# Rewriting the step lists of five engines and the PSUM bank table of a hybrid decoder layer

**Trace summary.** One profiled execution on the slowest core, in us unless ns is written; L12 is line 12 of the kernel. 1 busy time (PEld: TensorE's weight loads), 2 busy tenths in 40 slices (PEclk: granted clock), 3 DMA queues, 4 the chain that ended last, 5 costly groups with the idle time before them and its releaser, 6 DMA issues.

```text
span 1912.5 us, 29925 instructions; the slowest of 8 cores (1877.5 to 1912.5 us)
## 1 busy us (share of the span) xinstructions
PE 1709.6 (89%) x9212; PEld 807.8 (42%) x9212; DVE 1456.5 (76%) x2550; ACT 1072.1 (56%) x1741; POOL 158.3 (8%) x293
## 2 busy tenths in 40 slices
PE   0987776879999999999999998989899999999895
PEld 0742333434444444444444444434444444444342
DVE  6787869648498788978978797868697878886634
ACT  6657675335464567365846576456636575555512
POOL 0022010200011001010101001100101010100000
PEclk9788997989999999999999999999999999999898
DMA  8579898999878449563667446645557457533441
GB/s 198 184 168 224 217 255 188 253 240 243 224 224 267 162 137 302 188 224 135 221 218 234 169 170 239 225 175 196 192 188 240 181 186 267 176 139 136 154 153 64
DMA packets 84665, 380.38 MB, mean 199 GB/s; under 512 B 10272, under 2 KB 22816, under 8 KB 50080
## 3 DMA queue, kind: packets, MB, share of 16 engines
q1 hardware_dynamic: 71328, 336.78, 51.3%
q0 software_dynamic: 13184, 41.70, 12.7%
HBM read 330.99 MB, written 70.25 MB: 210 GB/s over the span
## 4 chain that ended last, share of the span: by engine, by line
PE 52%; DVE 19%; DMA 10%; issue 8%; ACT 6%; POOL 4%; DVEq 1%; SPq 0%; ACTq 0%; POOLq 0%
PE bank L513 17%; PE bank L707 11%; PE bank L495 4%; PE bank L496 4%; PE bank L685 4%; PE bank L642 3%; DVE ffb L1239 2%; POOL UG L1642 2%; POOL U L1636 2%; DMA U<-UG 2%; PE bank L461 2%; DVE R__63_105 L1031 2%; DVE xc L1004 2%; PE bank L560 1%; DMA ring<-w_ff2b 1%
## 5 line engine op out<-in xcount | busy, mean ns | idle before, releaser
L513 PE MATMUL bank<-h2b,ring 128*128 128x512 bf16 x1920 | 426.6, 381 | 6.4 <-DVE B__62_104 L1022 6.3
L707 PE MATMUL bank<-ffb,ring 128*128 128x512 bf16 x1536 | 341.4, 380 | 13.1 <-DMA ring<-w_ff2a 10.7
L513 PEld LDWEIGHTS bank<-h2b,ring 128*128 128x128 bf16 x1920 | 187.7, 98 | 233.6 <-issue 12.9
L1575 ACT ACTIVATE rl<-bank 128x512 f32<-128x512 f32 x256 | 148.4, 594 | 229.0 <-DVE ffb L1239 112.8
L707 PEld LDWEIGHTS bank<-ffb,ring 128*128 128x128 bf16 x1536 | 149.5, 98 | 192.7 <-issue 16.4
L1239 DVE TENSOR_TENSOR ffb<-rl 128x512 bf16<-128x512 f32 x256 | 168.2, 687 | 56.9 <-ACT rl L1575 53.9
L1524 ACT ACTIVATE bb<-R,avec 128x512 bf16<-128x512 f32 x128 | 85.1, 713 | 111.6 <-DVE R L1179 111.6
L513 PE MATMUL bank<-hb,ring 128*128 128x512 bf16 x640 | 145.1, 384 | 0.0
L1179 DVE SCALAR_TENSOR_TENSOR R<-R,avec,bank 128x512 f32<-128x512 f32 x128 | 92.6, 744 | 41.8 <-PE bank L513 18.3
L1636 POOL DMA_DIRECT2D U<-UG x128 | 69.4, 552 | 621.3 <-ACT UG L1472 506.4
L1642 POOL DMA_DIRECT2D UG<-U x128 | 69.4, 551 | 468.5 <-ACT U L1448 464.4
(11 more groups left out here) (283 smaller groups left out, 3042.2 us busy)
## 6 DMA issues: line engine op xcount, KB each, us to landing
ring<-bf_ff1a SPq DMA_DIRECT2D x28, 1024.0 KB, 7.1
ring<-bf_ff2a SPq DMA_DIRECT2D x28, 1024.0 KB, 6.5
ring<-bf_ff1b SPq DMA_DIRECT2D x28, 1024.0 KB, 7.5
ring<-bf_ff2b SPq DMA_DIRECT2D x28, 1024.0 KB, 5.6
ring<-sc_c SPq DMA_DIRECT2D x28, 896.0 KB, 6.2
ring<-bf_in SPq DMA_DIRECT2D x21, 1024.0 KB, 5.4
xt<-xT SPq DMA_DIRECT2D x16, 1024.0 KB, 7.8
sc_z<-xt SPq DMA_DIRECT2D x8, 2048.0 KB, 7.1
```

The costliest lines, as they stand in the source:

```text
L513: ins = PE.matmul(b[:], w[:, m % 4, kt, :], rhs(kt), start=kt == 0, stop=kt == 7)
L707: ins = PE.matmul(b[:], w[:, m % 2, kt, :], ffb[:, kt, :], start=kt == 0, stop=kt == 15)
L1575: ACT.activation(rl[m % 2][:], held["f1", n, hf, m][:], AF.Relu).then_inc(S["relu"], 1)
```

**Old kernel.**

- time, median of 3 runs (lowest, highest): 1905.28 us (1901.5, 1907.4)
- profiled execution, its own time: 1913.57 us
- its span, slowest core (7): 1912.5 us
- spans of the 8 cores: 1877.5 to 1912.5 us
- PE busy: 1709.6 us, 89%
- DVE busy: 1456.5 us, 76%
- ACT busy: 1072.1 us, 56%
- mean granted TensorE clock, core 7: 0.952

**Task.**

```python
D_MODEL = 1024; BATCH = 16; SEQ = 2048; MEM_LEN = 256; D_FF = 4 * D_MODEL; CA_HEADS = 4
...
def memory_cross_attention(h, mem_n, w_q, w_k, w_v, w_o):
    bsz, seq, _ = h.shape
    mlen = mem_n.shape[1]
    q = (h @ w_q).reshape(bsz, seq, CA_HEADS, CA_HEAD_DIM)
    k = (mem_n @ w_k).reshape(bsz, mlen, CA_HEADS, CA_HEAD_DIM)
    v = (mem_n @ w_v).reshape(bsz, mlen, CA_HEADS, CA_HEAD_DIM)
    scores = jnp.einsum('bshd,bmhd->bhsm', q.astype(jnp.float32), k.astype(jnp.float32))
    probs = jax.nn.softmax(scores * (CA_HEAD_DIM ** -0.5), axis=-1)
    out = jnp.einsum('bhsm,bmhd->bshd', probs, v.astype(jnp.float32))
    out = out.reshape(bsz, seq, D_MODEL).astype(h.dtype)
    return out @ w_o
...
    h = layer_norm(x, ln_in_g, ln_in_b)
    for l in range(DEPTH):
        z = h @ w_in[l]
        u_s5 = z[..., :D_S5]
        x_lru = z[..., D_S5:D_S5 + D_LRU]
        gate_lru = z[..., D_S5 + D_LRU:]
        y_s5 = s5_mixer(u_s5, s5_a_re[l], s5_a_im[l], s5_log_dt[l], s5_b_re[l], s5_b_im[l],
                        s5_c_re[l], s5_c_im[l], s5_d[l], s5_w_glu[l], s5_b_glu[l])
        y_lru = rglru_mixer(x_lru, gate_lru, conv_w[l], conv_b[l], lru_w_a[l], lru_b_a[l],
                            lru_w_x[l], lru_b_x[l], lru_lambda[l])
        y = jnp.concatenate([rms_norm(y_s5, g_s5[l]), rms_norm(y_lru, g_lru[l])], axis=-1)
        h = layer_norm(ALPHA * h + y @ w_mix_out[l], ln1_g[l], ln1_b[l])
        mem_n = layer_norm(mem, mem_ln_g[l], mem_ln_b[l])
        ca = memory_cross_attention(h, mem_n, w_q[l], w_k[l], w_v[l], w_o[l])
        h = layer_norm(ALPHA * h + ca, ln2_g[l], ln2_b[l])
        ff = jnp.square(jax.nn.relu(h @ w_ff1[l])) @ w_ff2[l]
        h = layer_norm(ALPHA * h + ff, ln3_g[l], ln3_b[l])
    return h
```

**Modification.** All five strings of `ORDER` and the string of `BANKS` are replaced. No function, tile, instruction, transfer or semaphore value of a step is touched: each letter stands as often in each string as before, so every engine issues the same steps, in another interleaving. The new lists keep other distances in steps between the steps that feed a relay or a cast and those that read what it brings. In the middle chunks TensorE's string has, for instance, `xfffxfffffffggfyyyygg` before and `xyxfffffffffffggylyyy` after around the first relay (the first `gg` reads U4), and `gyyyylyyyygggg` before and `gyyyyyyyylyyygggg` after in front of a GLU (`gggg`, which reads the second relay). The strings of POOL and SP differ in few places.

```diff
--- before.py
+++ after.py
@@ -41,61 +41,61 @@
 
 ORDER = {
     "PE": (
-        "fssssssssssssssssssfffffsmsssffffffggggsssssmmmmmsglgssmgmmmgmmlmlmmlmmmmmmmmmmmggggmmlmgmmmmxxxxxxxxmmmmmxmmm"
-        "fxxxxxxxffxfxfmmmmxxmffmmmfffflfllxlxxxxxxggggxgyyyyyyyyyyyylgyyygygyyyyyggggyygyyyyyyyfxyxxyyxyxxxxyyyxyyyyxx"
-        "xxxxxxyyxxxxxxxyyxxxffyxfffffffffyyyyyyyyggyyyyyyylllygggyygyylggyyyyyygyyyyygggyylygyyyyxxxxxxxxyxyyyyfxxyyxx"
-        "xxxxxyfxxffxxxxxxxffxfffggggfffylyyygyyyyyyyyyyyyygylylylyggyyyyyyyyyyyylyyggggyyygyxxxxyxxxxyxyyyyfxxxxxxxyxx"
-        "xxxxxxxxxfffxfffffffggfyyyyggyyyyyyyyyyyygllyggyyllyyyyyyyygyyyylyyyyggggyyygyyxxxxxxxxyxyyyyfxxxxxxxyxxxxxxxf"
-        "xxxxffffxffffffggylylylyyyyyyyyyggylyyyggygyyyygyyyyyyyygggglyyyygyyyyxxxxyfyyxxxxyxyyyyxxxxxxxxxyxxxxxfxxxxff"
-        "ffxffffggffyyyyggyyyygyyyyyyyyyglglylylygyyyyyyggggyylyyyygyyyyyyfyyxxxxxxxxyxyyyyxxxxxxxxxyfxxfffxxxxxxxffxff"
-        "fffggggyyyygyyygyyyygyyyyylgylylylyyyyggggyyyyyygylyyyyyyxxxxxxxxyyxyyyxxxxxxxxxyxxyxxxxxxxyxyyyyyyyyyyyyyyyyy"
+        "fssssssssssssssssssfffssfffmffffsfsssssssssgggglgmmmmmmggmmmgmmmmmmlllmggggmmmmgmmmmmmmmlmmmmmxxxxxxxxmmmmmmmx"
+        "fxxxxxxxfmmmmmmmmxxxxffffffffffxxxxxxxggggxllllgygyyyyyyyyyygyylyyygyyyyggggyyygyyyyyyyxxxxyxxxxyyxyyyyyfyxyyx"
+        "xxxxxxxfxxffxxxxyyxxxfffxffggyyfffyyyyygyyyyggyyygyyllyyygyylylyygyyyyyyyyyggggyyyyygylyyyyxxxxxxxxyxyfyxyyxxx"
+        "xxxxxyfxxxxxxxxxffxffffffffyygglyyyyyyyyyyggyyyyyggyylyglglyyyyyyyyyyyyylyyggggyyygyyxxxxxxxxyxyyfxxxxxxxyxxyx"
+        "xxxxxxxxyxfffffffffffggylyyyyyyyyyyylyylyylgggyygyyyygyygyyyyyyyylyyyggggyyygyyxxxxxxxxyxyyyyfxxxxxxxyxxxxxxxx"
+        "xxxfffxffffffffggylyyyyyygggyyygyyygyyyglylylyyyyyyyyyyylyyyyyyggggyyygyxxxxyxxxxfyxyyyyxxxxxxxxxyxxxxxxxxxfff"
+        "xffffffffggyggyyyyyyyyyyyggyyyyylylylgylygyyyyyyyyygglggyyyyyyyygyxxxxxxxxfyxyyyyyxxxxxxxyxxxxxxxxxxxffffxffff"
+        "fffggylggyyyyyyyyyyyyyyyggylylgglyyyyyyggggyyyyygylyyyyyyxxxxxxxxyyxyyyxxxxxxxxxxxxxxxxxxyxyyyyyyyyyyyyyyyyyyy"
         "yyyyyyyyyyyyyyyyyyyyyyyyyyyyyyy"
     ),
     "ACT": (
-        "sffsfssfssssssssssssssssffffssffsfsmmfffsmssmfsfllffffmmmmsssssmmmsglgssgmmgmllmmlmmmlmmlmlmmlgglggmmglmmgfmmm"
-        "mxxxmxmmmfxmmmxmfxxxxfxxffxxxffxffxfxxxfxxfmmmmxxxxmffmmmflfflflfllllxllxxxxxxgxxxlyyyyyylyyyygyylyyyygggggggf"
-        "fgyyyyyyyyffyffxyyyxffxxyyyxxyxxyxxyxxxxxxxxxxxyxxxxxxxxyxfffyxzfxfffxfxffxxffllyyzyzyzzyyyyyyyyyyllyylgggglly"
-        "lylyylgyyyygglgyygylgyyfyyyxxfxxxyxxxxxyfyfxxffxffxxyxxxxxxxyzxxxxffzzffzzxxxxffxxfflxxffxxfflyylyyygyyyyyyyyy"
-        "yyglllgglllyylyyyylyyyyylyyggggygyfygfyxxxxyxxxxxxyfyfxxxxxffxxxxxxxyxxxxffzxzzxxxffffzxzxfffxxfffxxffllyyyyyy"
-        "yyyyyyyyyyglllggllllylyyygylyyyylyyyyggggygyfygfyxxxxyxxxxxxyfyfxxxxxffxxxxxxxyxxxxffzxzzxffxzzxffffxxfflxxffx"
-        "xfflyylllyyyyyyyyyyyyyygggllllglyyyylyyygggglgyyfyygyyyyfxxyffffyffxxyxxxxxxyyxxxxxxxxxxxxxxxxyzxxffzzxfxfzfzf"
-        "xxfflxxfffxxflyyyyyyyyygyyyyyyyglglllglllylyygglgygyylgyyfyygyyyfyyfyfffffyxxxxyxxxxxxyyxxxxxxxxxxxxyzxxxxffzz"
-        "fffzzxxxxffxxfllxxfxxfffyyyyygyyygyyygyyyyylglllllllggyygygygyylgylyyyyyyyxxxxyyxxxxxxyyxxxxxxxxxxxxxxxxyxxxxx"
-        "xxxyxxyzyyzzzzyyyyyyyyyyyyyyyyyyyyyyyyyyyyyyyyyyyzzzzz"
+        "ffsssfsfssssssssssssssssffffssffssffssmmfffmmfllffffsssssssssmlmmmsgmmmggmmgmmmllgglggmlgmmlmglmmmmllmmmmlmmmm"
+        "fxxmxfmxmmmmmmxfxxxxxfxxffffxxxxxxfmfmmmmmmmxxxxxxxfxfffffllffffxxxxxlllxgxxxxlyyglyylylyyyylyyyglyyylygggggff"
+        "gygyyyyyyyxxyxxyyxxyyyxyxyfxxfffyxffxyxxxxxxxxxxffxxxxffxxxyfxffxxflfxxlxxfyffyyyyyyyyyygyyygyyllylyzglzzgllyl"
+        "yyzzyylyyggyygygygylygfyylyyfxxxxyxxfxxxxyxxfffffyxxxxxxxxyxxzffxxxxzzxxzzxfxfxxfffxxffxxfffllyyylyyyyyyyyyyyy"
+        "yggllgglllylyylyyyylyyyylyyggggygyfygfyxxxxyxxxxfxxyfxxxxffxxxxxxxxfxxxxyfxxxxyxzfxfffxxfffxxffflflfzzzzyylyyy"
+        "yyyyyylylyyyylgglllgygylyyyylyyyylyyyggggygyfygfyxxxxyxxxxxxyfyfxxxxffxxxxyxxxxxxxxffzxxzzxxffffzxzxfffxxfllxx"
+        "ffffyylyyyyyygyyygyyygyyglllllllyyyylyyylyyyyyyggggygyfygfyxxxxffxffxxxxxyxxyxxxyxxxxxxxyxxxxzffxzzxxxffffzxzx"
+        "fffxxfffxxffllyyyyyyyyyyyyggyyyylllglglllyylyylyygyyggylyygyyygyfygfyxxxxffxffxyxxyxxyxxxxffxxxxyxxxxxxxxzxzzx"
+        "xfxffzfzfxxfffxxllxxffffyylyyyyyyyyyyyyyyggllgglllllyyggyggygyylygylyyyyyyxxxxyyxxxxxxyyxxxxxxxxxxxxxxxxxxxxxx"
+        "xxxxyyyzyyzzyyyyzzyyyyyyyyyyyyyyyyyyyyyyyyyyyyyyyzzzzz"
     ),
     "DVE": (
-        "sfffsfsfsfffsssmsmmmmlggggggggmgggglllmmmmmmllmmlmlmmmmllmmllggggmmlmmgllggfmmmmxxxxxmmxffmfmxxxmmxfxxfxxxxffx"
-        "xxxxmmxmmmmmmmmlllllllxlxxxxgxgxgxxxggllggggyylyylyygyylyygyygyylyylyyyyyyyggggygggyyfyyfyyfyfyffyxfyyxyfxxxxy"
-        "yyxyxxyyxyyxxxxxxxxxxxxyyyxxxyyxxyxzxxxxzzzyylyylyylyyggyygyygyygyyglyygyggggyygyllyllyyyllyylgyylyygggyylyglg"
-        "gyylyyfyxxxxffxfxyyxxxxyyyyyfxxfxfyfxxxyxxxyxxxzzzzxxxxxxxxxxlggyygyygyygyygyygyygygyygyggyylylylyllylylylyyll"
-        "yylyyyyyylylyylggggyygyggfyyfxffxyxxxxyxxxxyyyyyfxxxyxxxfxxxxxfxfzxzxxxxzxzxxxxggyygyyggyyggyygyygyylyylyygyyg"
-        "gyllllyyllyyyllylyylyyyyylyllyyyyggggyygyggfyyfyffxxxxxxyxxxxyyyyyfxxxyxxxfxxxxxfxfzxzxzxxzxxxxxxlllyyggyygyyg"
-        "yylyygyygyygyygggyyggyllylylyyllylyylyyyyygglggllyygyyggyyfyyffxfxyfffyyyfxxxxyxxxxyyyyyxxyxxxxxxxxxxzxxzzxxxz"
-        "xxxxxgggyygyygygyyggyygyygyygyygylyylylllylyllyyyllyllyygggylyygllyygyygyygfyfffyyfyfffyyxyxxxxxyxxyxxyyyyxxyx"
-        "xxxxxxxxxzzzzxxxxxxxxxxgggyygyygygyygyggyygyygyygyyllyylylyllyllyylyllgyggygyylyyglgygyylyylyyyxxxxxxyyxxxxyyy"
-        "yxxxxxxxxxxxxyyyxxxxxxyxxyxxyzzzzyyyyyyyyyyyyyyyyyyyyyyyyyyyyyyyyyyyyyyyyyyyyyyyyyyzzzz"
+        "ssffffsfsfffssssmmmmmlgggggggmgggggmmmllmmlmmlgglmlgglmmgmmmmmgllgllmmmmlmllmmmfxxmxxxmmfxffmmmmmxxxxfxxfffxxx"
+        "xxxxxxxmmmmmmmmlllxxlxxxgxgxggxxxgllglyylyygygyylyylglyylygyglyygyllyyyyyyggggyyyggyygyyfyfyffyxxyxxxxyyxyyxyx"
+        "xfyyfyyfxfyxyxxxxxxxxxxxxxyyyxxxxxxyxylylgyygyygyygygyygygyygygygygygzyylyyllylzylylyzyzyylyyllyygyyggyglyygyl"
+        "ggyyfyllyyyxfffxxxxxyxxxxyyyxxfffyfyxxxyxxxxxxxzzzxxzxxxxxxxxlyygygyygyygyygyygyygygyygggyygylylyllyllylyylyyl"
+        "lyylyyyylyylyylggggyygyggfyyfyffxxxxxxyxxxxyyyfxxxxfxxxxxxxfxyfyxyxxxxxzxxxxzzzlgggyygyygyygyylyylyylyylyylyyg"
+        "ggygyggylylyyllyylyylyyyylyylyylyggggyygyggfyyfyfxfxxxxxyxyxxxyyyyfyxxxxfxxxxxxxfxfzxxzxxxzxzxxxxlggyygyygyygy"
+        "gygyygygyygygygylyyllllyylylyyllylyylyyyyyllyylyyyyggggyygyggfffyyxxfyxxxxffxxxxfyyxxyxyxxxyyxxxxxyxfzxzxxxxzx"
+        "zxxxxggggyygyygyygyygyygyygyygyyglyylylylyllyllyyllyyllyyyylgyyggylyylyygyygyggfyyfxxffxxxxfyfxyyxxyyyxyfyxxxx"
+        "fxxxxxxxxzxzxzxxxzxxxxxlggyygygyygyygyygyygyygyygyggyyllylyllylylylyllyyggyggylyygylgygyylylyyyxxxxxxyyxxxxyyy"
+        "yxxxxxxxxxxxxxxxxxxyxxxxyyyyyzzyyzyyzyyyyyyyyyyyyyyyyyyyyyyyyyyyyyyyyyyyyyyyyyyyyyyzzzz"
     ),
     "POOL": (
-        "wwwwsmwgwwwwgwwwwwgwwwwwwwgwwwwwwwwwgggggggggggg"
+        "wwwwsmwgwwwwgwwwwwgwwwwwwwwgwwwwwwwgwggggggggggg"
     ),
     "SP": (
-        "kkksfxskmlkmkmlmwwwmwwfmxmmwwwwwkklkwkwwklkwkkkwwkkkfwkwkwwkkwwwwwwwwzzwxwwwwwwwwwwwwwlwwwwlwwwwwwfwwwzwzwxwww"
-        "wwwwwwwwwwwwwlwwwlwwwwwwwwwwfwzwwzwxwwwwwwwwwwwwwwlwwwwlwwwwwwwwwwfwzwwzwxwwwwwwwwwwwwwlwwwwwlwwwwfwwwwwwwzwwz"
-        "wxwwwwwwwwwwwwwwwlwwwlwwwfwwwwwwwwzzxwwwwwwwwwwwwwwwwwwwwwwwwwwwwwwwwwwzzwwwwwwwwwwwzz"
+        "kkksfxskmmlkkmlmwwmwmwfwxmmwwwwwwkkkwklwkklkwkwkkwkkwkwkwfwwwkwwkwwwwwwwwwwwwwwwzwwwzlwxwwwlwwwwwfwwwzzwwwxwww"
+        "wwwwwwwwwwwwwwlwwlwwwwwwwwwwfwwwwwwzzwxwwwwwwwwwwwlwwwwlwwwwwwwwwwfwzwwzwxwwwwwwwwwwwwwwwlwwlwwwwwwwwwwwfwzwwz"
+        "wxwwwwwwwwwwwwwwwlwwwwlwwwwwwwwfwwzwwzwxwwwwwwwwwwwwwwwwwwwwwwwwwwwwwwwzwzwwwwwwwwwwzz"
     ),
 }
 
 BANKS = (
-    "01234567012345670123456701234567012345670123456273405627305621730521302134675034503453210674532106745306721453"
-    "67102456371024563710245637102453712560712560716043257160432571604325716043257160432571604372516043725160742516"
-    "07423516074235160742351607423516074235160742351607423516074235160742351607423516074235160742351607423516074235"
-    "16074235607142603571603571603560427135604271356042713560427135604271356042713560427135604271356042713560427135"
-    "60427132571325761325706132547061325470613425706134257061342570613425706134257061342570613425706134257613042576"
-    "13042576130425761304256173042517304256173042561730425617304256173042561730425617304256173042561730425617304256"
-    "17342506173425061734250617342506172506731257431257431717251725170643251706432517064325170643251706432517064325"
-    "17064325170643251706432517064325170643251706432517064351720643517206435172064351720643517206435172064351720643"
-    "51720643517206435172064351720643517206435172064351720647351247351024736510247365102473651024736510247365102473"
-    "65102473651024736510247365102473651024736510247365102473651024736510247365102473651024736510247365"
+    "01234567012345670123456701234567012345670124356701243567024351672043516720435167216721046721350467230621547306"
```

(9 more changed lines are left out.)

**After the run.** New time over old: 0.983, so faster.

With the new lists the kernel takes 1877.4 us (median of 4 runs: 1870.1, 1871.0, 1883.7 and 1954.5 us). Before it took 1905.3 us (median). Some executions, whatever the kernel, show a lower granted clock on some cores and take longer, and such runs, here the one of 1954.5 us, are left out of the ratios and comparisons. The ratio is 0.983, with a 95% interval of 0.980 to 0.986: 28 us faster by the medians of all runs, 34 us with the highest left out (1871.0 us). The profiled execution took 1883.7 us, with a span of 1882.7 us on its slowest core (core 2), and TensorE is busy for 91% of it where it was 89%.

A forecast was written before the change was run, and what follows sets the result against it. TensorE was taken to bound the kernel once the start is over. 19 us given back against 9 us of new waits: 1905.3 - 19 + 9 = 1895.3 us, given as 1896 us, range 1878 to 1911.

The forecast's parts named there:

- What the relays would give back in the middle: After 600 us: 9 of the 12.4 us in front of L560 and 4 of the 13.8 us in front of L523.
- 11 against 5 steps in front of U4 in an earlier chunk: In front of L523, one earlier chunk: claimed distance from the step that ends U, part of the count of 4 us.
- 9 us of new waits: Set against the gain: DVE, busy for 80% of the steady stretch, becomes late for other readers, costing 9 us.
- The path that the prediction gave to a slower kernel: Start waits only move; middle DVE and ScalarE work bunches, some 2 us per chunk over 7: 1912 us, slower 0.18.
- can give back only time in which TensorE waits: Whole kernel: TensorE's matmuls stay the same in number and shape, so only its waiting time can be gained.
- What the start would give: First 600 us: 6 of 16.6 us back, from waits for w_ff2a (10.7 us) and behind the sc_o stores (5.9 us).
- The doubt that a longer distance moves no byte faster: At the start, DMA engines are busy for 97% from 300 to 400 us, so only 6 of 16.6 us were counted.

**Why the prediction was wrong in size, and what the cause is.**

The change was forecast to bring 9 us (1896 us, range 1878 to 1911) and brought 28 us (1877.4 us; 34 us by 1871.0 us, the median of the three lowest runs). The direction was right and the size was not. (The sum itself, 1905.3 - 19 + 9 = 1895.3 us, rounds to 1895.)

**The main cause.** TensorE bounds the kernel in the middle chunks, and there the new lists let it wait less, mostly for the two relays that carry the S5 data between the tiles U and U4 by 16 small DMAs each, and let its clock fall less often. Between the same two steps of its list, near 600 and near 1770 us, the time went from 1188.7 to 1157.8 us (medians of the six cores with complete records), 30.9 us. Of it 17.6 us are idle time (56.6 to 39.0 us), and 13.3 us are busy time on the same matmuls (1132.1 to 1118.8 us), which a higher granted clock returned. Three of the six cores of the profile before had up to 48 us of this stretch at a granted clock of 0.81, which no core after had. Against the three that had none the difference is 25.8 us (1183.6 to 1157.8 us): 18.0 us of idle time and 7.8 us of clock. From 600 to 1800 us the lower clock level was granted 7 to 12 times a core before and 3 to 7 times after. The idle time in front of the matmuls that read a relay went from 26.4 to 11.8 us, 14.6 us of those 17.6.

With only the relay waits of TensorE taken from the old lists, the kernel took 1881.5 us instead of 1904.8 us. The relays are not all of it, though. With these waits taken from both kernels, the new lists were still 17.0 us shorter over this stretch (1147.4 against 1164.4 us), more than half of the difference; which of the moved steps of VectorE and ScalarE gave that was not isolated.

**What the relays would give back in the middle: right.** The prediction took 13 us from the two relay waits (9 us from the wait for U in front of the GLU, 4 us from the one for U4). On the slowest cores after 600 us the first of these fell from 12.4 us to no row at all and the second from 13.8 to 9.4 us; over six cores the waits that a relay ended fell from 22.8 to 11.1 us, 11.7 us. One of its counts is wrong: 11 against 5 steps in front of U4 in an earlier chunk stand nowhere in the lists; from the step that ends U the fourth chunk has 11 steps in the new list and 13 in the old one.

**"9 us of new waits": this step failed.** It was argued from VectorE's load of 80% that longer relay distances must make it late for other readers. Some waits did grow: those for the attention's tiles P and ba, by 5 us together. But those in front of the matmuls that read h2b, ysq and YS fell from 16.5 to 6.2 us (six-core medians), so the idle time that is not in front of a relay's readers shrank by 3 us (30.2 to 27.2 us) instead of growing by 9. With the relay waits taken from both kernels, 10.5 of the 17.0 us that remained between them were idle time. The path that the prediction gave to a slower kernel, VectorE and ScalarE bunched behind other steps, fell with it; its sum did not come out either, as 14 us of new waits against 13 us from the relays lose 1 us, or 10 us with the 9 us on top, and not 7.

**The clock: a term that the sum lacked.** The prediction said that the change "can give back only time in which TensorE waits" and counted a wait at its own length. The trace of before shows that it can cost more: behind a gap of 5.0 us in front of the GLU, the same 16 matmuls took 6.16 us instead of 3.62 us, at a granted clock of 0.57. When 14 useless matmuls were put into each of seven such gaps and every wait was kept, the GLU took 3.61 us again on six of the eight cores, and TensorE's own work over the middle stretch shrank by 7 us (1126.6 to 1120.1 us; 12 us by all six cores). In the new lists this term is 7.8 of the 25.8 us, or 13.3 of the 30.9 us by all six cores. The Trainium skill, page "TensorE: Matmul & The Clock Gate", section "HAM oscillation — how this bites in real kernels", describes this for a kernel that waits for DMA between its tiles: the wait throttles TensorE, the next tile starts cold, and half of the throttled time is lost. The trace agrees: the GLU behind the gap lost 2.5 of its 6.2 us.

**What the start would give: put at 6 us, and worth nothing.** On the slowest cores the wait for the cast tile w_ff2a did fall, from 10.7 to 1.6 us, and the one for sc_o (5.9 us) vanished. But a wait of 18.6 us for the GLU's weights appeared (11.8 to 18.6 us over the eight cores), and the wait for n_xb, the input of the first norm, grew from 27.6 to 34.9 us. Step 188 of TensorE's list, which lies behind both waits that were priced, came at 408.3 us before and at 412.1 us after (six-core medians). With the old start and the new lists only from step 188 on (near 410 us) the kernel took 1875.4 us, as fast as with all of the change. The doubt that a longer distance moves no byte faster where DMA is busy for 97% should have been applied to all of the 16.6 us (10.7 and 5.9 us) and not to 10.6 of them. Between step 188 and step 284 (near 600 us) the new lists then gained 8 us: step 284 came at 599.8 us before and at 595.4 us after. The prediction had no term for this stretch, and it was not taken apart.

Put together: 13 us of relays was right, 6 us of start should have been about 0, minus 9 us of new waits should have been plus 3, and the clock's 8 to 13 us was missing.

**What to carry to other kernels.**

Where TensorE bounds the kernel, price a gap in front of it by the gap and by the slower matmuls behind it: compare the time of one group directly behind a gap with the same group elsewhere. In the stretch where TensorE was the bottleneck, waits that disappeared were worth about their length: 25.5 us of relay waits taken out alone gave 19 to 24 us, because 10 us came back in front of other matmuls and the clock gave 4 to 9 us. In the start, where DMA was busy for 97%, the waits that disappeared came back under another name. And a cost set against a gain for "waits that may appear" needs a row that shows the reader arriving early, not only a busy engine. And before two cores are compared, compare their granted clock: here some cores stood at 0.81 for up to 138 us while others did not, and the slowest core was one of them.

**What the runs showed of the hardware that was not expected.**

A gap of 3 us already had a fallen clock behind it. Two equal groups of 16 matmuls in the kernel before (TensorE's timeline, core 7), the second behind a wait for P:

```profile
915.62 1.06 PE L654 MATMUL bank<-ident_b,P 128*128 128x128 bf16 x16
919.76 1.86 PE L654 MATMUL bank<-ident_b,P 128*128 128x128 bf16 x16 [3.08 <-DVE P L1203]
```

The windows in front of the gap and behind it (columns as above):

```profile
913.00:916.70 3.70, 3.68 (x29) 2.06 (x27) 3.42 (x12) 3.70 (x15) 0.00 (x0) 1.00 0.35 108
919.40:922.80 3.40, 3.04 (x20) 2.24 (x21) 3.40 (x5) 2.43 (x6) 0.00 (x0) 0.52 0.15 63
```

The group behind the gap took 1.86 us instead of 1.06 us, at a granted clock of 0.52, nearly all of it the lower level. Not every gap of this length has a slower group behind it; a GLU on core 0 of the same trace:

```profile
1456.43 3.61 PE L560 MATMUL bank<-UG,ring 128*128 128x512 bf16 x16 [2.90 <-DMA UG<-U]
```

And useless matmuls into a bank that is already claimed were enough to keep the clock up: with 14 of them in the gap the GLU took 3.61 us on six of eight cores, against 4.97 to 6.43 us behind the empty gap. On the other two cores, where 2.5 and 3.6 us stayed empty behind the 14, it took 5.30 us.
